# Two row halves for the RWKV products, and the decay mask of the gated delta rule formed in PSUM

**Profiler page.** The page is one execution under the profiler, slowest core; times in us unless marked ns, Lnnn a source line. Parts: engine busy times, 40 slices in busy tenths (PEclk is TensorE's granted clock), DMA queues, the critical chain, the costliest instruction groups (busy, mean ns, idle before and its releaser), DMA issues.

```text
span 2199.4 us, 34862 instructions
## 1 busy us (share of the span) xinstructions
PE 1935.8 (88%) x14122; PEld 1073.2 (49%) x14122; DVE 644.9 (29%) x1365; ACT 441.5 (20%) x800; POOL 301.2 (14%) x371
## 2 busy tenths in 40 slices
PE   3994978987999999999969867897789999999996
PEld 1343667854444444444434445877444444444442
DVE  1005566434211111111120338546232111111111
ACT  1013443312111111111110234514111111111111
POOL 0001040403840000000000101222068000000000
PEclk9997877798999999999989977869799999999998
DMA  8991000024899999999759400000449999999991
GB/s 324 348 355 42 13 2 3 3 104 172 322 374 360 371 370 369 369 357 374 301 184 366 166 8 8 5 1 3 179 182 384 362 371 371 368 366 363 371 372 70
DMA packets 97126, 518.56 MB, mean 236 GB/s; under 512 B 16256, under 2 KB 22016, under 8 KB 40064
## 3 DMA queue, kind: packets, MB, share of 16 engines
q1 hardware_dynamic: 80736, 505.57, 59.0%
q10 hardware_dynamic: 16288, 11.56, 1.8%
HBM read 515.20 MB, written 1.90 MB: 235 GB/s over the span
## 4 chain that ended last, share of the span: by engine, by line
PE 81%; DVE 10%; ACT 2%; DVEq 2%; issue 2%; ACTq 2%; DMA 1%; PEldq 0%; PEld 0%; SPq 0%
PE P L692 21%; PE P L1204 20%; PE P L1233 11%; PE P L1245 10%; PE P L1187 8%; PE P L892 5%; DVE PR L1700 2%; DVE W L1700 2%; PE P L718 2%; ACTq L1329 1%; PE P L689 1%; DVE hT L1736 1%; DMA ring<-in_w_in 1%; DVE z L1700 1%; DVE ring L1700 1%
## 5 line engine op out<-in xcount | busy, mean ns | idle before, releaser
L1204 PE MATMUL P<-ring,PR 128*64 128x512 f32 x2080 | 457.6, 592 | 3.1 <-DVE PR L2251 3.1
L1204 PEld LDWEIGHTS P<-ring,PR 128*64 128x64 f32 x2080 | 151.4, 137 | 296.5 <-issue 296.5
L692 PE MATMUL P<-ring,hT 128*128 128x512 f32 (+2 forms) x640 | 270.3, 586 | 26.5 <-DVE hT L1736 12.5
L1233 PE MATMUL P<-W,z 128*64 128x512 f32 x1040 | 237.5, 598 | 2.7 <-ACT z L1627 2.7
L1245 PE MATMUL P<-PR,z 128*128 128x512 f32 x520 | 234.1, 593 | 2.5 <-DVE PR L2260 2.5
L692 PEld LDWEIGHTS P<-ring,hT 128*128 128x128 f32 x640 | 126.0, 210 | 168.2 <-issue 141.9
L1700 DVE TENSOR_TENSOR PR<-P,PR 128x256 f32<-128x256 f32 (+1 forms) x111 | 63.6, 588 | 483.3 <-ACT PR L1623 432.1
L1187 PE MATMUL P<-z,PR 128*128 128x128 bf16 x2080 | 178.2, 219 | 0.9 <-DVE z L1700 0.9
L1187 PEld LDWEIGHTS P<-z,PR 128*128 128x128 bf16 x2080 | 135.5, 98 | 53.2 <-issue 53.2
L2260 DVE COPY PR<-P 128x512 f32<-128x512 f32 x65 | 44.9, 691 | 366.4 <-PE P L1233 366.4
L1233 PEld LDWEIGHTS P<-W,z 128*64 128x64 f32 x1040 | 69.5, 136 | 161.1 <-issue 161.1
(11 more groups left out here) (356 smaller groups left out, 2111.7 us busy)
## 6 DMA issues: line engine op xcount, KB each, us to landing
ring<-in_moe_w_gu SPq DMA_DIRECT2D x130, 2048.0 KB, 9.3
W<-in_moe_w_down SPq DMA_DIRECT2D x130, 1024.0 KB, 7.3
ring<-in_ada_w SPq DMA_DIRECT2D x24, 2048.0 KB, 11.8
ring<-in_w_in SPq DMA_DIRECT2D x20, 1024.0 KB, 13.9
ring<-in_w_out SPq DMA_DIRECT2D x4, 2048.0 KB, 9.2
ring<-in_shared_w_gu SPq DMA_DIRECT2D x2, 2048.0 KB, 8.4
ring<-in_w_in SPq DMA_DIRECT2D x4, 672.0 KB, 9.4
PR<-in_gdn_conv ACTq DMA_DIRECT2D x6, 384.0 KB, 12.6
```

The lines of the kernel that those rows point to most:

```text
L692: return pe.matmul(out, lhsT, rhs, start=start, stop=stop)
L1204: last = pe.matmul(P[64 * s:64 * s + 64, gb, :], xe[i][:, k, 64 * s:64 * s + 64], v3(ring[s0 + s][:, :], KD)[:, k, :], start=k == 0, stop= ...
L1233: last = pe.matmul(P[64 * s:64 * s + 64, xy[h], :], aeT[i][:, f, 64 * s:64 * s + 64], down[s0 + s][:, f, 512 * h:512 * h + 512], start=f = ...
```

**Starting point.**

| what | value |
|---|---|
| time, median of 3 runs | 2199.75 us (2196.01 to 2200.06) |
| the profiled execution: its time, its span | 2201.21 us, 2199.4 us |
| granted TensorE clock, mean | 0.92 |
| busy: PE, PEld | 1935.8 us (88%), 1073.2 us (49%) |
| busy: DVE, ACT, POOL | 644.9 us (29%), 441.5 us (20%), 301.2 us (14%) |
| share of the chain that ended last: PE, DVE, ACT | 81%, 10%, 2% |

**Reference program.**

```python
# GDN, direction d, head h, tokens s (key) and t (query); G = cumulative log decay
decay[s, t] = exp(G[t] - G[s]) if s is at or before t in the direction, else 0
A[s, t]  = beta[t] * (k[s] . k[t]) * decay[s, t]      # strictly before: the triangular system
QK[s, t] = (q[t] . k[s]) * decay[s, t]

# RWKV, direction d, head h; the tilde arrays carry the decay of their token
PB[s, :] = Bh[s] . [Ktl[t], Rt[t]]      # 64-channel products, all pairs of tokens
PK[s, :] = Kh[s] . [Ktl[t], Rt[t]]      # AT, MT, PB, PK after masking
R  = MT @ v + Ktl @ S0                  # right side; S0 is the cached state, sample tokens only
RS = Rt @ S0
```

**Patch.** For RWKV, two heads are transposed at once with 128 channels, so that the odd head's channels lie on partitions 64 to 127. The products of an even and an odd head (e = 0 and 1) then read different row halves of TensorE and write different banks, one behind the other. The state is laid out likewise, and the tiles `RS` and `R` of the sample are split by e.

For GDN, the difference of cumulative decays is no longer formed on VectorE. For each head TensorE adds two products in PSUM, one of a diagonal of -1e30 with a strict triangle (the mask) and one of the broadcast log decay with a triangle (the cumulative sum), and ScalarE applies the exponential with the other token's negated sum as its bias.

```diff
@@ TensorE, GDN
-                        if d == 0:
-                            pe.wait_ge(gtri_ready, l * 2 + (g + 1))
-                        mm(b, cst("ones"), gtri[g][:, d, :, :].rearrange("p h n -> p (h n)"), True, True
-                           ).then_inc(filled, 1)
+                        for h in range(HEADS):
+                            mm(b[:, 128 * h:128 * h + 128], cst("far"), cst(f"strict{1 - d}"), True, False)
+                            last = mm(b[:, 128 * h:128 * h + 128], gg[:, d, g, h:h + 1].to_broadcast([128, T]),
+                                      cst(f"tri{d}"), False, True)
+                        last.then_inc(filled, 1)
@@ TensorE, RWKV
-                    for d in range(2):
-                        for name, src in (("KTt", Ktl), ("RT", Rt), ("BT", Bh), ("KhT", Kh)):
-                            b = tile(l, (name, g, d))
-                            for h in range(HEADS):
-                                last = turn_narrow(b[0:64, 128 * h:128 * h + 128], src[g][:, d, 64 * h:64 * h + 64], ident)
-                            last.then_inc(filled, 1)
+                    for name, src in (("KTt", Ktl), ("RT", Rt), ("BT", Bh), ("KhT", Kh)):
+                        b = tile(l, (name, g))
+                        for d in range(2):
+                            for q in range(2):
+                                c0 = 128 * (2 * d + q)
+                                last = pe.transpose(b[:, c0:c0 + 128], src[g][:, d, 128 * q:128 * q + 128], ident)
+                        last.then_inc(filled, 1)
...
-                        for hp in range(2):
-                            for name, src in (("PB", BT), ("PK", KTh)):
-                                b = tile(l, (name, g, d, hp))
-                                for h in (2 * hp, 2 * hp + 1):
-                                    last = mm(b[:, 256 * (h % 2):256 * (h % 2) + 256], src[g][:, d, h, :],
-                                              KRT[g][:, d, h, :, :].rearrange("p s t -> p (s t)"), True, True)
-                                last.then_inc(filled, 1)
+                        for name, src in (("PB", BT), ("PK", KTh)):
+                            out = [tile(l, (name, g, d, e)) for e in range(2)]
+                            for q in range(2):
+                                for e in range(2):
+                                    part = slice(64 * e, 64 * e + 64)
+                                    ins = pe.matmul(out[e][:, 256 * q:256 * q + 256], src[g][part, d, q, :],
+                                                    KRT[g][part, d, q, :, :].rearrange("p s t -> p (s t)"), start=True,
+                                                    stop=True, skip_group_check=True)
+                                    if q == 1:
+                                        ins.then_inc(filled, 1)
...
-                            if g:
-                                mm(b[:, c0:c0 + 64], KRT[g][:, d, h, 0, :], S0T[:, d, h, :], True, False)
-                            last = mm(b[:, c0:c0 + 64], MT[g][:, d, h, :], v_h, not g, True)
-                    last.then_inc(filled, 1)
+                        for e in range(2):
+                            part = slice(64 * e, 64 * e + 64)
+                            pe.matmul(out[e][:, 64 * (2 * d + q):64 * (2 * d + q) + 64], KRT[1][part, d, q, 0, :],
+                                      S0T[part, d, q, :], start=True, stop=False, skip_group_check=True)
+                        for e in range(2):
+                            h = 2 * q + e
+                            ins = pe.matmul(out[e][:, 64 * (2 * d + q):64 * (2 * d + q) + 64], MT[1][:, d, h, :],
+                                            z[:, 1, Z_V + 64 * h:Z_V + 64 * h + 64], start=False, stop=True,
+                                            skip_group_check=True)
@@ ScalarE, GDN
-                        act.wait_ge(dec_v, l * 4 + (2 * g + d + 1))
-                        act.activation(PB[g][:, d, :, :], PB[g][:, d, :, :], ACT.Exp, scale=-1.0).then_inc(dec_a, 1)
+                        name = ("row", g, d)
+                        b = f(l, name)
+                        for h in range(HEADS):
+                            last = act.activation(PB[g][:, d, h, :], b[:, 128 * h:128 * h + 128], ACT.Exp,
+                                                  bias=ngc[:, d, g, h:h + 1])
+                        done(last, name)
@@ VectorE, GDN
-                for g in range(2):
-                    for d in range(2):
-                        for h in range(HEADS):
-                            last = dve.tensor_scalar(gtri[g][:, d, h, :], cst(f"tri{d}"), gg[:, d, g, h:h + 1], None,
-                                                     ALU.mult)
-                    last.then_inc(gtri_ready, 1)
-                for g in range(2):
-                    for d in range(2):
-                        name = ("row", g, d)
-                        b = f(l, name)
-                        for h in range(HEADS):
-                            last = dve.tensor_scalar(PB[g][:, d, h, :], b[:, 128 * h:128 * h + 128],
-                                                     gc[:, d, g, h:h + 1], -1.0, ALU.subtract, ALU.mult)
-                        done(last, name)
-                        dve.drain()
-                        dve.tensor_scalar(PB[g][:, d, :, :], PB[g][:, d, :, :], 0.0, None, ALU.max).then_inc(dec_v, 1)
-                for g in range(2):
-                    for d in range(2):
-                        dve.wait_ge(dec_a, l * 5 + (2 + 2 * g + d))
-                        tt(PB[g][:, d, :, :], PB[g][:, d, :, :], many(cst(f"tri{d}"), HEADS), ALU.mult)
-                    dve.drain()
+                    dve.wait_ge(empty["A"], tiles.emptied(l, ("row", g, 1)))
```

More of the change, by code:

```diff
@@ L81 @@
                ("cos", 64), ("sin", 64), ("before", 64), ("iota", 2 * T + CAP), ("index", 64)] + \
-              [(f"level{k}_{d}", 64) for k in range(LEVELS) for d in range(2)] + [("eye", 64)]:
+              [(f"level{k}_{d}", 64) for k in range(LEVELS) for d in range(2)] + [("eye", 64), ("far", 128)]:
     CONSTS[_n] = (CW, _w)
@@ L105, in constants @@
             c[f"level{k}_{d}"] = np.concatenate([mask[64 * b:64 * b + 64, 64 * b:64 * b + 64] for b in range(2)])
+    c["far"] = -BIG * (p == f)
     c["eye"] = p % 64 == np.arange(64)[None, :]
@@ L160, in plan @@
     t += [(("qkT", g, s), "A") for g in range(2) for s in range(2)]
-    t += [(("row", g, d), "V") for g in range(2) for d in range(2)]
+    t += [(("row", g, d), "A") for g in range(2) for d in range(2)]
     t += [((s, g), "V") for g in range(2) for s in ("kk", "qk")] + [(("kS", 1), "V"), (("qS", 1), "V")]
@@ L166, in plan @@
     t += [(("cum", 0), "A"), (("suf", 0), "A"), (("cum", 1), "A")]
-    t += [((s, g, d), "A") for g in range(2) for d in range(2) for s in ("KTt", "RT", "BT", "KhT")]
+    t += [((s, g), "A") for g in range(2) for s in ("KTt", "RT", "BT", "KhT")]
     for g in range(2):
         t += [(("cc", 1), "A"), (("S0T", 1), "V")] * g
-        t += [((s, g, d, hp), "V") for d in range(2) for hp in range(2) for s in ("PB", "PK")]
-    t += [(("RS", 1), "A"), (("R", 0), "A"), (("R", 1), "A")]
+        t += [((s, g, d, e), "V") for d in range(2) for s in ("PB", "PK") for e in range(2)]
+    t += [(("RS", e), "A") for e in range(2)] + [(("R", 0), "A")] + [(("R", 1, e), "A") for e in range(2)]
     t += solve_tiles("rwkv")
@@ L272, in build @@
         SP = sb("small_params", 3088)
-        SM = sb("small", 1648)
+        SM = sb("small", 1664)
         most = ctx.enter_context(nc.sbuf_tensor("more_blocks", [128, 1 + 2 * MORE], I32))
@@ L319, in build @@
                         ("nT", 32), ("stage", 512), ("nalog", 8), ("gg", 16),
-                        ("beta", 16), ("t16", 16), ("gcs", 32), ("egs", 32), ("nqk", 16), ("mx", 4), ("sum", 4),
+                        ("beta", 16), ("t16", 16), ("gcs", 32), ("ngc", 16), ("egs", 32), ("nqk", 16), ("mx", 4), ("sum", 4),
                         ("comb", 128), ("scores", 64), ("sel", 64), ("w64", 64), ("st8", 48), ("ecc", 8)]:
@@ L323, in build @@
             o += w
-        assert o <= 1648
+        assert o <= 1664
         modT = sm["modT"].rearrange("p (l m k g) -> p l m k g", l=LAYERS, m=6, k=KD)
@@ L331, in build @@
         gc = sm["gcs"][:, 0:16].rearrange("p (d g h) -> p d g h", d=2, g=2)
+        ngc = sm["ngc"].rearrange("p (d g h) -> p d g h", d=2, g=2)
         egc = sm["egs"][:, 0:16].rearrange("p (d g h) -> p d g h", d=2, g=2)
@@ L367, in build @@
         AT, MT, PB, PK = ([u4(work(g, 1024 * k, 1024)) for g in range(2)] for k in range(4))
-        gtri = PK
         qkT = [work(g, 1024, 1024, 64).rearrange("p (s h t) -> p s h t", s=2, h=HEADS) for g in range(2)]
         Rt, Ktl, Bh, Kh, E, Ei, Ex, Fs = ([v3(work(g, 512 * k, 512), 2) for g in range(2)] for k in range(8))
-        KRT = [work(g, 4096, 2048, 64).rearrange("p (d h s t) -> p d h s t", d=2, h=HEADS, s=2) for g in range(2)]
```

(118 more changed lines are left out.)

**Predicted.** Experts, most of the time, stay untouched; TensorE is RWKV's chain until VectorE's emptying sets the pace, and TensorE's added products hold GDN's start. 2 x (4 + 11.5) = 31 us less gives 2169 us, range 2152 to 2186.

**Effect.** New time over old: 0.9774, so faster.

| | before | after |
|---|---|---|
| time, median | 2197.88 us (2195.89 to 2200.06, 4 runs) | 2149.41 us (2142.79 to 2151.56, 4 runs) |
| ratio to before | | 0.9774, 95% interval 0.9749 to 0.9799 |
| span of the profiled execution | 2199.4 us | 2147.0 us |
| granted TensorE clock, mean | 0.92 | 0.933 |
| busy PE, DVE, ACT | 1935.8, 644.9, 441.5 us | 1889.4, 616.1, 438.5 us |

The account below looks back on a forecast made before the run.

Parts of the forecast that it names:

- GDN, 4 us a layer: Gated delta rule preparation: first product with beta still starts near 264.5; second group's masks (1.6 us) and wait (1.5) go.
- RWKV, 11.5 us a layer: RWKV preparation: 7 us from the second group's PB and PK plus 4 us from the state products, per layer.
- It sets the pace: RWKV second group's PB and PK: TensorE's 13.63 us halves to 6.8, VectorE's emptying takes 6.1; 7 us gained.
- Those with the value rows stay at 3.67 us: RWKV products behind PB and PK: the 16 records with the value rows keep their 3.67 us, so gain nothing.
- 4 us more: RWKV state products, 32 of the 64 records behind: each gains up to half of 0.3 us, 4 us a layer.
- 19 us a layer: RWKV part's gain if weight loads overlap on the two halves and the clock stays up, giving near 2154 us.
- The slower rival: Both preparations: slow-clock mask products delay the chain 7 us a layer, row halves run serially; near 2215 us; slower 0.06.

**Why the prediction was right in direction and too small.**

The forecast was 31 us less and 2169 us, with 2152 to 2186 as the range. The kernel gained 48.5 us, and its 2149.41 us lie just below the range.

**The main cause.** The RWKV preparation, from VectorE's last write of the prompt's decayed arrays to the first product of the RWKV solve ("the stage"), gained 44.1 us of trace time: from 48.4 us a layer to 25.6 us in layer 0 and 27.2 us in layer 1. The second row half of TensorE is the larger part of it: with all odd-head products of the stage put on the even heads' 64 rows (so that their own values are left out) and everything else as changed, 27.0 of the 44.1 us were gone and the kernel took 2175.11 us in place of 2149.41. It works in two ways. Directly, the 32 records of one group's PB and PK take 3.72 us in place of 7.17 at the same clock. And less of the stage runs at TensorE's low clock: 35 us a layer before, 9 and 14 us after. The clock was not kept high: it falls 21.6 and 22.7 us after the stage's start, where it fell after 18.3 and 18.7 us before. But now only 4.0 and 4.5 us of the stage are left when it falls, in place of 30.2 and 29.8 us.

**GDN, 4 us a layer: right.** The forecast let the VectorE work ahead of the first product with beta go, put 8 us of new mask products on TensorE in its place, and left 3.1 us of the second group's masks and wait to be gained, which it called 4. Measured were 7.16 us of mask products and a gain of 4.2 and 4.0 us; in layer 0, 3.1 us of it lie in the second group's part and 1.1 us ahead of the first product. With this half alone the kernel gained about 8 us (ratio 0.9963, interval 0.9942 to 0.9985), and in its trace the RWKV stage stayed at 48.44 us.

**RWKV, 11.5 us a layer: the right stage, but half the size.** Its two terms, 7 and 4 us, add to 11 and not to 11.5, which moves the sum by 1 us. The steps that failed, in layer 0:

- *"It sets the pace", 7 us for PB and PK.* VectorE does set the pace, with 5.4 us for each group's masks. But the forecast took only the second group's products as gained and put the first group's products and the shorter transposes at nothing. In the kernel before, VectorE waited 2.25 us for the first group's products, 0.83 us ahead of the state's scaling and 0.85 to 0.95 us ahead of each of the second group's tiles; all but 0.2 us of that is gone. Up to VectorE's last mask the stage shrank from 32.5 to 19.8 us, so this term was 12.7 us. From the state's scaling on, which is the second group's part, it was 8.5 us (14.2 to 5.7); the other 4.2 us lie ahead of that: 2.2 us on the way to the first mask (10.6 to 8.5 us), 1.4 us in the first group's masks (6.8 to 5.4 us) and 0.6 us in the wait for the state.
- *"Those with the value rows stay at 3.67 us".* They were unchanged instructions, and the forecast kept their duration from a row that was measured at the low clock. The prompt's took 2.00 us, because they now run before the clock falls.
- *State products, "4 us more".* The forecast set all three sets of products (RS, the prompt's R and the sample's R) behind VectorE's last mask. RS and the prompt's R fit in beside the masks, so behind VectorE 16.0 us became 5.8, a term of 10.1 us. The state products' own overlap is the small part of it: with the odd heads' state products moved behind the even heads', 3.2 us a layer were lost.

The missed clock is the largest of these by the estimate that follows. The forecast kept the high clock out of its sum and named it in a side remark ("19 us a layer", "near 2154"), which came nearest to the 22.8 and 21.3 us measured.

**The clock, priced.** A microsecond at the low clock cost about half a microsecond: with odd heads on the lower half the same instructions took 35.4 us in layer 0 and 44.3 us in layer 1, with 15 and 34 us at the low clock. By that price, an estimate, the 26 us less at the low clock in layer 0 are worth up to 13 of the 22.8 us gained, and the 21 us less in layer 1 up to 11 of 21.3; where VectorE sets the pace it is less. So at most about half of the gain is clock. That the rest, some 10 us a layer, is near the forecast's 11.5 doesn't confirm its terms, which came out at 12.7 and 10.1 in place of 7 and 4.

**The slower rival** (mask products at the low clock, row halves one behind the other, first group at the low clock; 2215 us) did not come. The mask products ran at 7.16 us for 64, 0.11 us each, at a granted clock of 1.00; the halves overlapped, and the first group's 32 records took 3.72 us, also at 1.00.

**What was given back.** Nothing of it was forecast: at the end VectorE waits 12.2 us for TensorE's sequencer to pass the skipped expert pairs, in place of 6.8 us. The wait was 12.0 to 12.3 us in all six traces with the new RWKV code and 9.1 us with the GDN half alone, so it goes with the program. Why the changed program passes them more slowly was not tried.

**What stays open.** What makes the clock fall in this stage, and when. With odd heads on the lower half the clock fell 24.8 us after the stage's start in layer 0 and 19.0 us in layer 1, on the same instructions. Using both halves is not needed for a high clock (the second group's products ran at it on one half in layer 0, 7.12 us), and in these runs the time at the low clock was short in both layers only where PB and PK used both. Open too is what brings the 17.1 us of the stage's gain that stayed with one row half; the transposes of two heads at once and the other order of tiles were not tried alone.

**What to carry to other kernels.**

Before a row's duration goes into a sum, read the granted clock of its stretch, and ask whether the change moves that row to the other side of the fall: unchanged products took 3.67 us at 0.5 and 2.00 us at 1.0. Where products use 64 rows, try laying them out so that half of them use partitions 64 to 127, even if that means other transposes: here 32 records took 3.72 us in place of 7.17. When TensorE gets faster than the engine that empties it, ask which work that stood behind can slide in beside the emptying: here it was RS and the prompt's R. Where the clock falls in the middle of a stage, shortening what comes ahead of the fall also moves work from the low clock to the high one: 30 us were left behind it before, and 4 us after. Give a stage's forecast two numbers, one for each level of the clock, and let the range span them.

**What the runs showed of the hardware.**

**The halves overlap though the program doesn't alternate.** With four records of the lower half, then four of the upper, 32 records of 256 columns took 3.83 us; on one half alone they took 7.17 us. In layer 0 the first two records start 0.01 us apart, and the next two 0.32 us behind them. The Trainium skill, "TensorEngine Tiling (Array Packing)", section "Key Properties", says that tiles of the array operate independently and can load weights and multiply in parallel; the trace agrees, with 0.12 against 0.22 us a record. The Trainium skill, "TensorE: Matmul & The Clock Gate", section "The mechanism" of its part on packing small matmuls, says that products keep their program order in start and end; by that rule four records of one half would have held up the other half. Only the last of four could lie beside the first of the next four, so that eight records need at least six times 0.22 us, 0.16 us a record by this estimate, and the rate of 0.12 us would not have come. The measurement decides: since the records of one half take 0.22 us each, the first record of the upper half started ahead of three records of the lower half that stand before it in the program. With eight records of each half the overlap was partial (1.57 us against 1.11 for RS), and with products over all 128 rows between the state products none was seen: the sample's R took 9.0 us in place of 5.7.

**One program, two clocks.** Layers 0 and 1 run the same instructions, and with one row half the stage had a mean clock of 0.79 in one and 0.62 in the other, and took 35.4 and 44.3 us.

**Skipping cost more in the changed programs.** The wait for TensorE's sequencer over skipped expert pairs was 6.8 us before, 9.1 us with the GDN half and 12.0 to 12.3 us with the new RWKV code.
